# All low halves of split weights on VectorE, and the norm step ahead of the attention steps

### Which function is being tuned?

```python
h = rms_norm(x, mix_norm_w[l])
proj = h @ w_in[l]
y_ssm = mamba2_mixer(z, xbc, dt_raw, ...)    # ends in a norm over each of 4 groups of 256 channels:
    yg = yg * lax.rsqrt(jnp.mean(yg * yg, axis=-1, keepdims=True) + NORM_EPS)
y_nsa = nsa_mixer(q, k_c, v_c, k_s, v_s, k_w, v_w, nsa_gate, ...)   # 16 heads of 64, masked softmax
g_ssm, g_nsa = jnp.split(jax.nn.sigmoid(merge_gate), 2, axis=-1)
merged = g_ssm * (y_ssm @ w_branch_ssm[l]) + g_nsa * (y_nsa @ w_branch_nsa[l])
x = x + merged @ w_out[l]
h = rms_norm(x, ffn_norm_w[l])
x = x + moe_ffn(h, router_w[l], router_b[l], w_gate_up[l], b_gate_up[l], w_down[l], b_down[l])
```

### What was edited?

The table of the units whose low half GpSimd forms (those of kind mg and bs, twelve in all) is gone, with its semaphore; VectorE forms every low half, at the same place in the token list. The token GR, which in the list before stands behind RW of step 0 (and so behind SC of step 2), now stands ahead of the loop of the attention steps, right behind the fourth GN. The place that the list takes as the first of the attention stage moves with it; no W token changes its place by that.

```diff
-POOL_UNITS = [u for n, u in enumerate(SPLIT_UNITS) if UNITS[u][0] in ("mg", "bs")]
...
-    out += [halves.pop(0), ("GN", 2), halves.pop(0), ("GN", 3)]
+    out += [halves.pop(0), ("GN", 2), halves.pop(0), ("GN", 3), ("GR", 0)]
     for k in range(17):
         if k + 2 < 16:
             out.append(("SC", k + 2))
         if k < 16:
             out.append(("RW", k))
-        out += {0: [("GR", 0)], 1: [("GX", 0)], 4: [("YS", 0)]}.get(k, [])
+        out += {1: [("GX", 0)], 4: [("YS", 0)]}.get(k, [])
...
         def low_ready(eng, i):
-            u = SPLIT_UNITS[i]
-            done = [w for w in SPLIT_UNITS[:i + 1] if (w in POOL_UNITS) == (u in POOL_UNITS)]
-            eng.wait_ge(wl_pool if u in POOL_UNITS else wl_ready, len(done))
+            eng.wait_ge(wl_ready, i + 1)
...
             for kind, k in TOKENS:          # GpSimd
-                if kind == "W" and k in POOL_UNITS:
-                    i = SPLIT_UNITS.index(k)
-                    pool.wait_ge(wh_ready, i + 1)
-                    g.tensor_tensor(WL[i % SPLITS][:], slot_view(k, SLOT), WHF[i % SPLITS], ALU.subtract
-                                    ).then_inc(wl_pool, 1)
-                elif kind == "XD":
+                if kind == "XD":
...
             for kind, k in TOKENS:          # VectorE
                 if kind == "W":
-                    if k not in POOL_UNITS:
-                        split(k)
+                    split(k)
```

More of the change, by code:

```diff
@@ L355, in hybrid_block @@
         x_in = [sem(f"x_in{t}") for t in range(T)]
-        wl_pool = sem("wl_pool")
         proj_free = [sem(f"proj_free{i}") for i in range(3)]
```

### What did one profiled run look like?

How to read it: one execution, slowest core, us unless ns; L and a number is a source line. 1 busy time by engine, 2 the same in 40 slices (tenths; PEclk the granted TensorE clock), 3 DMA queues, 4 the chain that set the end, 5 groups by cost and what they waited for, 6 DMA issues and landing times.

```text
span 1332.8 us, 17482 instructions
## 1 busy us (share of the span) xinstructions
PE 1234.6 (93%) x7089; PEld 661.9 (50%) x7089; DVE 444.1 (33%) x902; ACT 282.3 (21%) x507; POOL 149.0 (11%) x101
## 2 busy tenths in 40 slices
PE   7999996898899999999999898998989899898985
PEld 7999986777884443434434233332423333232321
DVE  6965446455633131221212213121221212122113
ACT  4673444453331010101101011010101001010001
POOL 1301345353630000000000000000000000000000
PEclk9999997899999999999999999999999999999998
DMA  7747433112698999999999999999999999999994
GB/s 239 209 129 228 127 106 116 64 64 95 236 363 342 395 432 426 430 427 430 427 430 427 428 428 428 430 427 430 427 430 427 431 427 430 427 428 429 426 428 205
DMA packets 79964, 454.08 MB, mean 341 GB/s; under 512 B 10160, under 2 KB 53296, under 8 KB 55344
## 3 DMA queue, kind: packets, MB, share of 16 engines
q1 hardware_dynamic: 76960, 451.30, 82.9%
q10 hardware_dynamic: 2960, 2.17, 0.6%
HBM read 452.40 MB, written 1.05 MB: 340 GB/s over the span
## 4 chain that ended last, share of the span: by engine, by line
PE 60%; DMA 31%; DVE 6%; ACT 1%; issue 1%; ACTq 1%; POOL 0%; DVEq 0%; SPq 0%
DMA ring<-in_w_gate_up_dram 28%; PE psum L1043 19%; PE psum L1057 10%; PE psum L757 9%; PE psum L760 7%; PE psum L1032 5%; PE psum L1083 3%; DMA ring<-in_w_down_dram 3%; PE psum L711 2%; DVE AMX L1754 1%; PE psum L930 1%; DVE YV L1706 1%; DVE WL L1472 1%; PE psum L967 1%; PE psum L1014 1%
## 5 line engine op out<-in xcount | busy, mean ns | idle before, releaser
L1043 PE MATMUL psum<-ring,ZS 128*64 128x512 f32 x1504 | 355.2, 616 | 14.2 <-DMA ring<-in_w_gate_up_dram 14.2
L1043 PEld LDWEIGHTS psum<-ring,ZS 128*64 128x64 f32 x1504 | 100.0, 134 | 230.3 <-issue 192.5
L1906 DVE TENSOR_TENSOR X<-X,psum 128x1024 f32<-128x1024 f32 x64 | 75.3, 1217 | 388.7 <-PE psum L1083 388.7
L1057 PE MATMUL psum<-ring,HT 128*64 128x512 f32 x784 | 176.6, 596 | 20.3 <-DMA ring<-in_w_down_dram 19.6
L1890 DVE TENSOR_SCALAR ZS<-psum 128x512 f32<-128x512 f32 x32 | 22.1, 692 | 315.1 <-PE psum L1043 315.1
L1043 PE MATMUL psum<-slot,ZS 128*64 128x512 f32 x528 | 123.8, 615 | 2.0 <-DMA slot<-in_w_gate_up_dram 2.0
L1057 PEld LDWEIGHTS psum<-ring,HT 128*64 128x64 f32 x784 | 54.4, 136 | 129.9 <-issue 104.0
L1391 ACT ACTIVATE HT<-psum 128x512 f32<-128x512 f32 x32 | 19.1, 597 | 324.3 <-PE psum L711 324.3
L1472 DVE TENSOR_TENSOR WL<-ring,WH 128x2048 fp32r<-128x2048 f32 (+1 forms) x30 | 71.2, 2377 | 46.0 <-ACT WH L1184 46.0
L1184 ACT ACTIVATE WH<-ring 128x2048 fp32r<-128x2048 f32 (+1 forms) x42 | 78.5, 1873 | 10.2 <-issue 6.1
L1043 PEld LDWEIGHTS psum<-slot,ZS 128*64 128x64 f32 x528 | 35.6, 134 | 73.3 <-issue 64.7
(11 more groups left out here) (322 smaller groups left out, 1306.6 us busy)
## 6 DMA issues: line engine op xcount, KB each, us to landing
ring<-in_w_gate_up_dram SPq DMA_DIRECT2D x94, 2048.0 KB, 33.8
ring<-in_w_down_dram SPq DMA_DIRECT2D x49, 2048.0 KB, 35.1
slot<-in_w_gate_up_dram SPq DMA_DIRECT2D x33, 2048.0 KB, 33.7
ring<-in_w_in_dram SPq DMA_DIRECT2D x30, 1024.0 KB, 5.5
slot<-in_w_down_dram SPq DMA_DIRECT2D x15, 2048.0 KB, 35.0
ring<-in_w_branch_ssm_dram SPq DMA_DIRECT2D x4, 1024.0 KB, 4.9
ring<-in_w_branch_nsa_dram SPq DMA_DIRECT2D x4, 1024.0 KB, 5.0
ring<-in_w_out_dram SPq DMA_DIRECT2D x4, 1024.0 KB, 4.9
```

The costliest lines, as they stand in the source:

```text
L1043: ins = mm(psum[64 * (c % 2):64 * (c % 2) + 64, c // 2, :], XTS[:, k, s], every_other_pair(w[:, 2048 * (k % 2):2048 * (k % 2) + 2048], c), ...
L1057: ins = mm(psum[64 * h:64 * h + 64, 2, :], lhs, w[:, at:at + 512], start=(j + hf + k == 0), stop=(j == 1 and hf + k == 2))
L1906: v.tensor_tensor(xo, xo, psum[:, 3 + 2 * t:5 + 2 * t, :], ALU.add).then_inc(o_read, 1)
```

### How fast was the old version?

| what | before |
|---|---|
| median time (lowest to highest of 3 runs) | 1339.52 us (1335.58 to 1339.84) |
| the profiled execution: its time, its span | 1334.48 us, 1332.8 us |
| PE (TensorE) busy | 1234.6 us, 93% |
| DVE (VectorE) busy | 444.1 us, 33% |
| ACT (ScalarE) busy | 282.3 us, 21% |
| POOL (GpSimd) busy | 149.0 us, 11% |
| granted TensorE clock, 200 to 240, 240 to 280, 280 to 320 us | 0.83, 0.87, 0.91 |
| share of the DMA engines in 440 to 560 us | 0.99 to 1.01 |

### What was predicted before the run?

No engine is full in the attention stage; a chain of waits through four engines bounds it. 14 + 9 + 2.5 - 10, about 16 us, plus 2 from the clock, off 1339.5 gave 1321.5; forecast 1322 us, 8 in 10 between 1311 and 1333.

### What happened to the run time?

Change in run time: -0.29%.

| | before | after |
|---|---|---|
| median time | 1336.61 us (16 runs) | 1332.7 us (16 runs) |
| ratio after to before | | 0.9971, 95% interval 0.9961 to 0.9982 |
| profiled execution: time, span | 1334.48, 1332.8 us | 1332.45, 1330.7 us |
| VectorE busy | 444.1 us | 445.1 us |
| GpSimd busy | 149.0 us | 91.7 us |

The kernel became 3.9 us faster where 18 were forecast. VectorE is as busy as before: 27.5 us of new splits (twelve of 2.29 us) took the place of what it had stood still.

The account below looks back on a forecast made before the run.

Parts of the forecast that it names:

- What the change removes: Attention stage: stalls of negations, 14 us, and of norm products, 9 us, go, plus 2.5 us from the norm step ahead.
- Why they stood still: Attention stage: small VectorE steps stand still while one of GpSimd's twelve low halves, 4.6 us each, runs.
- What the splits cost on VectorE: Attention steps: eight splits just before the copy of the transposed scores cost 1.2 us each, 10 us.
- 2 us won from the clock: Matmuls no longer following a long pause at a low granted clock: perhaps 2 us more gained.
- Splits ahead of the attention steps at no cost: Three or four of the twelve added splits come ahead of the attention steps, under long matmul runs; no cost counted.
- The norm step ahead, 2.5 us: Before the first transposed scores: table load and logarithms, 1.28 + 1.27 us, leave the way, gaining 2.5 us.
- The gain of the stage reaches the end: Expert stage starts its loads on attention-stage signals, so the attention stage's gain should reach the end one to one.
- The way to a slower kernel: Splits lie in full on the handover, 28.5 us against 25.5 removed: 1345 us; slower by over 0.3% had chance 0.06.

### Why was the prediction right and wrong?

**The main cause of the outcome.** The change took away some 25 us of stalls and waits, as forecast, and put the twelve moved splits on the way from one engine to the next, where they cost 21.5 us and not the 10 forecast; what is left is the measured gain of 3.9 us (1336.61 to 1332.7). The number that shows it: with the moved splits cut to 16 of 2048 columns and all else as in the change the kernel took 1311.21 us, 21.5 below the change. More of that is their place than their work: with the splits of the attention steps one step later in VectorE's order, full length (seven of the moved ones and two that VectorE always did), the kernel took 1319.2 us with VectorE as busy as with the change (445.2 and 445.1 us); by the traces the seven got back 10.2 of 16.5 us in this way. Whether a still better place would win back the rest was not tried.

**What the change removes: right in the sum.** The forecast took 14 us for the negations of row maxima that stood still beside GpSimd's splits, 9 for the norm products and 2.5 for the norm step ahead, 25.5 in all. In the trace after, sixteen negations take 2.7 us in place of 18.9 and the eight products 4.0 in place of 12.6. The kernel with the splits all but left out, which holds next to nothing of the added cost, was 25.4 us faster than the kernel before (1311.21 against 1336.56). That this meets the forecast's 25.5 so well is in part luck: between these two profiled executions (1334.48 and 1312.76 us) TensorE's waits in the attention steps fell by 14.2 us (24.5 to 10.3), and its busy time by 9.1 (1234.6 to 1225.5), the same matmuls at a higher granted clock, for which the forecast had 2 us.

**Why they stood still: right.** In the kernel before a negation of 128x4 elements began at 241.37 us and ended 3.34 us later, at 244.71; GpSimd's split had begun at 240.10 and ended at 244.68:

```profile
240.10 4.58 POOL L621 TENSOR_TENSOR WL<-ring,WH 128x2048 fp32r<-128x2048 f32 x1 [2.12 <-ACT WH L1184]
...
241.37 3.34 DVE L1754 TENSOR_SCALAR AMX<-AMX 128x4 f32<-128x4 f32 x1
```

With no split on GpSimd no such step took over 0.2 us. The Trainium skill, SBUF — State Buffer, "SBUF: two separate sides", states for this an exclusive lock on a pair of ports shared by the two engines, held for the whole instruction, against VectorE's operations in a two-port mode or with two inputs in SBUF. The trace agrees: the negation ended within 0.03 us of GpSimd's split, and the scores' row maxima, which read one input from PSUM, ran at their usual 0.42 us (at 297.49 us) beside another split of GpSimd (296.53 to 301.11).

**What the splits cost on VectorE: the step that failed.** The forecast said that eight splits would cost 1.2 us each, 10 us, from one passage before the change in which VectorE's split held the chain for 1.60 us. Measured are 21.5 us for twelve. By the list of tokens five of them stand ahead of the attention steps and seven in them; by the traces with full and with cut splits the five cost 3.3 us (below) and the seven 18.0, some 2.6 us each: more than the 2.29 us that one takes. Two things were missed.
- VectorE takes its work in order, and a split needs ScalarE's high half. ScalarE makes it (1.81 us) right after the exponentials and the read of the last product, and the copy of the transposed scores stood behind the split. In the step at 290 us TensorE's transposition ended at 290.9 us and the high half was there at 291.4, so the 2.29 us of the split began just when the copy could have begun, and the copy began at 293.6. VectorE's wait for the high half costs little by itself: with the splits cut short it waited as long (16.3 us in eight of the attention steps, 15.5 us in eight with the change) in a kernel 21.5 us faster. It matters because the split's whole length comes behind it. Before the change GpSimd stood in that wait (41.2 us in all), with no copy for TensorE behind it.
- TensorE pays twice. In that step it paused 2.4 us ahead of a product, and then the granted clock was 0.50, at which sixteen products took 1.98 us in place of 1.09. The forecast counted on 2 us won from the clock; in the profiled executions TensorE was busy for 1234.6 us before and after, so none of it came there (1230.7 in a second execution of the change). With the splits one step later it was 1227.9, with the splits cut short 1225.5. The clock over the attention steps was 0.88 before, 0.91 after and 0.96 with the later splits.

**Splits ahead of the attention steps at no cost, "under long runs of matmuls": not right for all.** Up to the third scores TensorE ran through: from the first to the third it took 15.8 us before the change (185.23 to 201.00 us), after it (186.81 to 202.58) and with the splits cut short (187.78 to 203.55). But VectorE fell behind: it began the last of these splits at 204.19 us and the row maxima of the third scores at 206.40, 3.8 us after TensorE began those scores, where with the splits cut short it was 0.8 us (204.31 against 203.55). So GpSimd weighted the first step's scores late, TensorE paused for it for 2.81 us, and eight matmuls soon behind the pause took 1.98 us in place of 1.22. With the splits cut short it did not pause there, and the fourth scores started 3.3 us sooner after the third.

The 1.6 us by which the changed kernel's first scores were late come from one run of 48 matmuls at a lower clock (7.45 us in place of 5.95). They are not put down to the change: in a second execution of it the first scores started at 185.36 us, and in the eight traces they start between 185.23 and 187.78.

**The norm step ahead, 2.5 us: too small.** With the splits already on VectorE it is worth 3.0 us (1335.67 against 1332.7), close to the forecast. Alone, with GpSimd's splits in place, it took 7.2 and 9.6 us off in two timings. It moves the first transposed scores forward, and with them the eight norm products, which then meet GpSimd's splits otherwise: they took 4.03 us behind a step that stood for 4.28 in the faster of its two traces (1328.48 us), 12.53 before. In the other (1334.58 us) they took 8.27 behind one of 4.33, no less than before. So why the gain is 7.2 to 9.6 us and not 2.5 is not shown; that both parts act on one stall is a reading of these traces. The times do show that the two do not add up: 0.9 and 7.2 to 9.6 us alone, 3.9 to 5.7 together. With the norm step ahead, the moved splits are a loss of 3.8 us (1332.4 against 1328.57 on one chip). The forecast added the parts as if they were independent.

**The gain of the stage reaches the end: right.** The expert stage started 2.1 us earlier in the profiled execution, and the span ended 2.1 us earlier.

**The way to a slower kernel** was the right one in kind: splits in full on the handover, 28.5 against 25.5 us. The splits came three quarters of the way, 21.5 us. The range of 1311 to 1333 us lay around a sum with the wrong size of that one term, and the gain was about a fifth of the one forecast. That 1332.7 us lies just inside the range is luck: the kernel before itself came to 1336.61 us in sixteen runs, 2.9 us below the three runs from which the forecast started, and as a share of before the range ended at 0.995, where 0.997 was measured.

### What carries over to other kernels?

Work that moves to a queue that runs in order takes its waits along: ask when its input is ready and when the next thing in that queue is wanted, and count what of its length falls behind the latter. If the input comes late, try it one step later, where it no longer waits; here that gave 13.5 us, more than three times as much as the whole change. And run two changes in one stage apart as well as together: here one part alone was better than both.

### What did the runs show of the hardware that had not been expected?

- A VectorE step of four elements per partition stood for 4.28 us, and another for 4.33, beside a GpSimd subtraction of 4.6 us, and which step is caught changes from one execution to the next: in two traces of one kernel the same eight products took 8.27 and 4.03 us.
- A pause of TensorE of 2.43 us was followed by a granted clock of 0.50 in the kernel after. A pause of 2.42 us in the kernel with the short splits was not: its sixteen products behind it took 1.09 us. The length of one pause does not tell; the trace does.
- The Trainium skill, GPSIMD Engine Reference, "3.1 Elementwise — side-by-side cycle accounting", gives 4497 ns on GpSimd and 2293 ns on VectorE for a float32 addition of two tensors of 2048 columns. The traces agree within 3%: GpSimd's subtraction took 4603 ns on average, VectorE's 2291 where nothing held it up.
